# One order of products for both Strassen stages, and GpSimd adding branch A to the left token half of branch B

**Profile.** How to read it: one execution, slowest core, us unless ns; L and a number is a source line. 1 busy time by engine, 2 the same in 40 slices (tenths; PEclk the granted TensorE clock), 3 DMA queues, 4 the chain that set the end, 5 groups by cost and what they waited for, 6 DMA issues and landing times.

```text
span 1281.8 us, 23601 instructions
## 1 busy us (share of the span) xinstructions
PE 1234.7 (96%) x9260; PEld 1179.4 (92%) x9260; DVE 754.8 (59%) x1441; ACT 544.1 (42%) x1167; POOL 365.6 (29%) x195
## 2 busy tenths in 40 slices
PE   5999999999999999999999999999998999897998
PEld 5999999999999999899999999999997999896785
DVE  6666758574656665634344266666667347789322
ACT  6554544535363643621212355555555444434211
POOL 1231212232231312122212111111116488853300
PEclk9999999999999999999999999999998999998999
DMA  6212120312212121133245511111602471314231
GB/s 203 69 36 68 35 82 18 82 35 71 70 41 68 35 66 36 50 101 99 66 133 184 162 34 33 33 33 33 147 4 77 152 167 34 102 68 147 83 119 38
DMA packets 147181, 99.82 MB, mean 78 GB/s; under 512 B 39025, under 2 KB 135106, under 8 KB 146850
## 3 DMA queue, kind: packets, MB, share of 16 engines
q1 hardware_dynamic: 147122, 99.04, 26.5%
HBM read 76.83 MB, written 23.20 MB: 78 GB/s over the span
## 4 chain that ended last, share of the span: by engine, by line
PE 43%; DVE 8%; POOL 3%; ACT 3%; issue 2%; POOLq 0%; ACTq 0%; DVEq 0%
PE pj L1296 24%; PE pj L1511 4%; PE pj L1711 3%; DVE scores L2040 2%; PE ps_e L1711 1%; POOL R L776 1%; PE ps_a L1585 1%; PE ps_a L1550 1%; DVE scores L2059 1%; PE ps_e L1585 1%; ACT scores L1109 1%; POOL w_l L770 1%; PE pj L1312 1%; PE ps_a L1711 1%; PE ps_e L1511 1%
## 5 line engine op out<-in xcount | busy, mean ns | idle before, releaser
L1296 PE MATMUL pj<-xn_h,w_h 128*128 128x352 f32 x1344 | 440.5, 328 | 0.1
L1296 PE MATMUL pj<-xn_h,w_l 128*128 128x352 f32 x1344 | 432.8, 322 | 0.0
L1296 PE MATMUL pj<-xn_l,w_h 128*128 128x352 f32 x1344 | 431.9, 321 | 0.0
L724 POOL TENSOR_TENSOR w_l<-w_raw,w_h 128x1024 fp32r<-128x1024 f32 x66 | 164.6, 2495 | 615.1 <-ACT w_h L852 590.3
L1296 PEld LDWEIGHTS pj<-xn_h,w_h 128*128 128x128 f32 x1344 | 252.7, 188 | 6.8 <-issue 5.8
L1296 PEld LDWEIGHTS pj<-xn_l,w_h 128*128 128x128 f32 x1344 | 253.5, 189 | 0.3
L1296 PEld LDWEIGHTS pj<-xn_h,w_l 128*128 128x128 f32 x1344 | 252.7, 188 | 0.0
L852 ACT ACTIVATE w_h<-w_raw 128x1024 fp32r<-128x1024 f32 x64 | 67.5, 1054 | 66.7 <-PE pj L1296 53.2
L770 POOL TENSOR_TENSOR w_l<-R,w_h 128x512 fp32r<-128x512 f32 x44 | 65.6, 1496 | 62.2 <-ACT w_h L1065 62.1
L1511 PE MATMUL pj<-xn_h,w_h 128*128 128x264 f32 x208 | 62.1, 298 | 2.7 <-POOL w_l L770 2.7
L1511 PE MATMUL pj<-xn_h,w_l 128*128 128x264 f32 x208 | 61.3, 295 | 0.0
(11 more groups left out here) (523 smaller groups left out, 2777.5 us busy)
## 6 DMA issues: line engine op xcount, KB each, us to landing
w_raw<-in_w_in_dram SPq DMA_DIRECT2D x116, 256.0 KB, 3.8
t_d<-t_h SPq DMA_DIRECT2D x32, 132.0 KB, 1.9
t_d<-t_l SPq DMA_DIRECT2D x32, 132.0 KB, 1.9
mg_d<-mg SPq DMA_DIRECT2D x2, 2112.0 KB, 9.8
xn_h<-t_d SPq DMA_DIRECT2D x4, 1056.0 KB, 5.3
xn_l<-t_d SPq DMA_DIRECT2D x4, 1056.0 KB, 7.4
hb<-mg_d SPq DMA_DIRECT2D x4, 1056.0 KB, 5.3
x_t<-in_x_prompt_dram SPq DMA_DIRECT2D x8, 512.0 KB, 8.3
```

Of the source, the lines that this page charges most:

```text
L724: g.tensor_tensor(w_l[p][:], w_raw[p][:], w_h[p][:].bitcast(F32), ALU.subtract).then_inc(w_lo_ready, 1)
L1296: mm = nc.tensor.matmul(pj[g][:, 0:W], w[:, kt, :], x[:, kt, span(g)], start=(kt == 0 and m == 0), stop=(kt == KT - 1 and m == 2))
```

**Starting point.**

| what | value |
|---|---|
| median of 3 runs | 1286.03 us (1285.82 to 1289.93) |
| profiled execution, its own time | 1283.65 us |
| its span | 1281.8 us |
| busy TensorE, VectorE, ScalarE, GpSimd | 96%, 59%, 42%, 29% |
| chain that ended last | TensorE 43%, VectorE 8%, GpSimd 3%, ScalarE 3% |

**Reference program.**

```python
def decoder_layer(x, hgrn_fn, swa_fn, norm_in, w_in, lb, a_gnorm, b_sinks, w_pa, w_pb, w_out):
    xn = rmsnorm(x, norm_in)
    qa, fa, ia, za, qb, kb, vb, zb, ga, gb = in_projection(xn, w_in)
    ...
    ha = oa.reshape(B, T, A_VW) * jax.nn.silu(za.astype(jnp.float32))
    ob, ck, cv = swa_fn(qb, kb, vb, b_sinks)
    hb = ob * jax.nn.silu(zb.astype(jnp.float32))
    pa = jnp.einsum('btc,cd->btd', ha.astype(x.dtype), w_pa)
    pb = jnp.einsum('btc,cd->btd', hb.astype(x.dtype), w_pb)
    merged = jax.nn.sigmoid(ga.astype(jnp.float32)) * pa + jax.nn.sigmoid(gb.astype(jnp.float32)) * pb
    y = x + jnp.einsum('btd,de->bte', merged.astype(x.dtype), w_out)
    return y.astype(x.dtype), S_new, ck, cv
```

**Modification.** Both stages take their products in the order 1, 2, 7, 6, 4, 5, 3. In the first stage product 3 thus comes last, adds onto what product 5 left in the banks, and its weights are made by `S4` in place of `V3`. GpSimd's sums move: in the first stage `S1` stands ahead of product 1, in the second `S1` alternates with product 1's remainders and `S2` with product 2's, and `S4` follows product 7's remainders in both. VectorE's token sums `pR1` to `pR4` move into the first stage, between its quarters. The loads of `w_pb` and of `w_out` wait for other steps, and two quarters of `w_out` get buffers of their own. The remainders of `w_out` move from GpSimd to VectorE, and the first four token tiles of the last product run the two passes with its high part first and the pass with its remainder after. GpSimd adds branch A to quarters 11 and 21 (the left token half), ahead of the remainders of products 5 and 3; VectorE still adds it to 12 and 22. The diff is cut; the lists of steps, which repeat these orders, and most of ScalarE's part, which follows them, are left out.

```diff
-GB_ORDER = [1, 2, 7, 6, 3, 4, 5]
-PB_ORDER = [1, 2, 7, 6, 4, 5, 3]
+ORDER = [1, 2, 7, 6, 4, 5, 3]
...
+        wo_rB = sb("wo_rB", [P, 4, 512], where=mg_area)
+        sb("mg_pad0", [P, 8 * 512], where=mg_area)
+        wo_rA = sb("wo_rA", [P, 4, 512], where=mg_area)
...
-        moving = {"g": {1: (0, 0), 2: (1, 0), 7: (0, 1), 6: (0, 0), 3: (1, 1), 4: (1, 0), 5: (0, 0)},
-                  "p": {1: (0, 1), 2: (1, 1), 7: (1, 0), 6: (0, 0), 4: (1, 1), 5: (0, 1), 3: (1, 1)}}
+        moving = {"g": {1: (0, 0), 2: (1, 0), 7: (0, 1), 6: (0, 0), 4: (1, 0), 5: (0, 0), 3: (1, 1)},
+                  "p": {1: (0, 1), 2: (1, 0), 7: (0, 0), 6: (1, 1), 4: (1, 0), 5: (0, 1), 3: (1, 1)}}
...
             load_sums(1)
-            sp.wait_ge(pool_done, when(pool, "gV3_3"))
+            sp.wait_ge(pool_done, when(pool, "gL6_3"))
             load_pb("11")
-            load_pb("12")
             sp.wait_ge(pool_done, when(pool, "gL4_3"))
             load_pb("22")
             sp.wait_ge(pool_done, when(pool, "gL5_3"))
             load_pb("21")
+            sp.wait_ge(pool_done, when(pool, "gL3_3"))
+            load_pb("12")
 
             def load_ma(c):
...
-            sp.wait_ge(dve_done, when(dve, "m11_3"))
-            load_wo("A")
-            sp.wait_ge(dve_done, when(dve, "m21_3"))
+            sp.wait_ge(pool_done, when(pool, "pL5_3"))
+            load_wo("A")
+            sp.wait_ge(pool_done, when(pool, "pL3_3"))
...
             def combine(step, into, a_, b_, op):
                 g.tensor_tensor(into, a_, b_, op).then_inc(pool_done, pool.tick(("gb" if step in pool.names["gb"] else "pb", 0), step))
 
-            def sums(stage, j):
-
-                g.wait_ge(r_loaded["21"], 64 if stage == "g" else 192)
-                g.wait_ge(r_loaded["22"], 64 if stage == "g" else 192)
+            def first_sum(stage, j):
+
+                for a_ in ("21", "22"):
+                    g.wait_ge(r_loaded[a_], 64 if stage == "g" else 192)
                 combine(f"{stage}S1_{j}", R_of("21", j), R_of("21", j), R_of("22", j), ALU.add)
+
+            def second_sum(stage, j):
+
                 g.wait_ge(pool_done, when(pool, f"{stage}S1_{j}"))
                 combine(f"{stage}S2_{j}", R_of("11", j), R_of("21", j), R_of("11", j), ALU.subtract)
 
...
-                combine(f"gV3_{j}", ring(v_l, j), R_of("12", j), R_of("11", j), ALU.subtract)
-
-            in_ring = lambda j: ring(v_l, j)
-            for j in each:
-                low_of("g", 1, j, R_of("11", j))
-            for j in each:
+            def thirds_and_fourths(stage):
+
+                third(stage, 0)
+                for j in each:
+                    if j < 3:
+                        third(stage, j + 1)
+                    low_of(stage, 7, j, ring(v_l, j))
+                for j in each:
+                    combine(f"{stage}S4_{j}", R_of("12", j), R_of("12", j), R_of("11", j), ALU.subtract)
+
+            g.wait_ge(dve_done, dve.at(("swa6", 0), "n3"))
+            for j in each:
+                first_sum("g", j)
+            low_of("g", 1, 0, R_of("11", 0))
+            low_of("g", 1, 1, R_of("11", 1))
+            second_sum("g", 0)
+            second_sum("g", 1)
+            low_of("g", 1, 2, R_of("11", 2))
+            low_of("g", 1, 3, R_of("11", 3))
+            low_of("g", 2, 0, R_of("12", 0))
+            g.wait_ge(dve_done, dve.at(("swa_l", 0), "n3"))
+            low_of("g", 2, 1, R_of("12", 1))
+            for j in (2, 3):
+                second_sum("g", j)
                 low_of("g", 2, j, R_of("12", j))
-                sums("g", j)
-            third("g", 0)
-            for j in each:
-                if j < 3:
-                    third("g", j + 1)
-                low_of("g", 7, j, in_ring(j))
+            thirds_and_fourths("g")
             for j in each:
                 low_of("g", 6, j, R_of("11", j))
-            fourth(0)
-            for j in each:
-                if j < 3:
-                    fourth(j + 1)
-                low_of("g", 3, j, in_ring(j))
             for j in each:
                 low_of("g", 4, j, R_of("22", j))
                 low(f"pB11_{j}", tile_of(xn_l, (0, 1), j), tile_of(hb, (0, 0), j), tile_of(xn_h, (0, 1), j))
             for j in each:
                 low_of("g", 5, j, R_of("21", j))
-                low(f"pB21_{j}", tile_of(xn_l, (1, 1), j), tile_of(hb, (1, 0), j), tile_of(xn_h, (1, 1), j))
-
-            for j in each:
+            for j in each:
+                low(f"pB21_{j}", tile_of(xn_l, (1, 0), j), tile_of(hb, (1, 0), j), tile_of(xn_h, (1, 0), j))
+            for j in each:
+                low_of("g", 3, j, R_of("12", j))
+
+            for j in each:
+                first_sum("p", j)
                 low_of("p", 1, j, R_of("11", j))
             for j in each:
                 low_of("p", 2, j, R_of("12", j))
-                sums("p", j)
-            third("p", 0)
-            for j in each:
-                if j < 3:
-                    third("p", j + 1)
-                low_of("p", 7, j, in_ring(j))
+                second_sum("p", j)
+            thirds_and_fourths("p")
+            def add_mg(c, j):
+                g.wait_ge(ma_loaded[c], 16)
+                g.wait_ge(dve_done, when(dve, f"e{c}_{2 * j + 1}"))
+                combine(f"a{c}_{j}", G_of(c)[:, j, :], G_of(c)[:, j, :], ma_of(c, j), ALU.add)
+
             for n, a_ in ((6, "11"), (4, "22"), (5, "21"), (3, "12")):
-                if n == 5:
+                if n in (5, 3):
                     for j in each:
-                        combine(f"pS4_{j}", R_of("12", j), R_of("12", j), R_of("11", j), ALU.subtract)
+                        add_mg({5: "11", 3: "21"}[n], j)
                 for j in each:
                     low_of("p", n, j, R_of(a_, j))
-            for x in "ABCD":
-                low(f"wo{x}", wo_part(x, 1), wo_part(x, 2), wo_part(x, 0))
-
         @block.scalar
...
             def high_mg(c, j):
-                a.wait_ge(dve_done, when(dve, f"a{c}_{j}"))
+                if c[1] == "1":
+                    a.wait_ge(pool_done, when(pool, f"a{c}_{j}"))
+                else:
+                    a.wait_ge(dve_done, when(dve, f"a{c}_{j}"))
                 high(f"m{c}_{j}", mg_rows(xn_h, c, j), G_of(c)[:, j, :])
 
-            a.wait_ge(pe_done, when(pe, "pP6_7"))
+            def high_wo(x):
+                a.wait_ge(wo_loaded[x], 16)
+                high(f"wo{x}", wo_part(x, 0), wo_raw[x])
+
             for j in each:
                 high_of("p", 5, j)
+                if j == 2:
+                    a.wait_ge(pe_done, when(pe, "pP4_7"))
                 high_mg("11", j)
-            a.wait_ge(pe_done, when(pe, "pP4_7"))
-            for j in each:
-                high_raw(f"pB22_{j}", (1, 1), j, (1, 1))
+            high_wo("A")
             for j in each:
                 high_of("p", 3, j)
                 high_mg("21", j)
-
-            def high_wo(x):
-                a.wait_ge(wo_loaded[x], 16)
-                high(f"wo{x}", wo_part(x, 0), wo_part(x, 2))
-
-            high_wo("A")
             high_wo("B")
             a.wait_ge(pe_done, when(pe, "pP3_7"))
+            high_wo("C")
+            high_wo("D")
             for c in ("12", "22"):
                 for j in each:
                     high_mg(c, j)
-            high_wo("C")
-            high_wo("D")
...
+            t.wait_ge(t_loaded[4], 32)
             for i in subs:
                 t.wait_ge(dve_done, when(dve, f"gU2_{i}"))
-                product("g", 3, i, eight[i])
-            t.wait_ge(t_loaded[4], 32)
-            for i in subs:
-                t.wait_ge(dve_done, when(dve, f"gP3_{i}"))
                 product("g", 4, i, eight[i])
             t.wait_ge(t_loaded[1], 32)
             for i in subs:
                 t.wait_ge(dve_done, when(dve, f"c21_{i}"))
                 product("g", 5, i, eight[i])
+            for i in subs:
+                t.wait_ge(dve_done, when(dve, f"c22_{i}"))
+                product("g", 3, i, eight[i], start=False)
 
             t.wait_ge(pool_done, when(pool, "pB11_3"))
             for i in subs:
-                t.wait_ge(dve_done, when(dve, f"c22_{i}"))
+                t.wait_ge(dve_done, when(dve, f"c12_{i}"))
                 product("p", 1, i, eight[i])
             t.wait_ge(pool_done, when(pool, "pB21_3"))
             for i in subs:
...
 
-            def token_tile(n, m, kt):
+            def token_tile(n, m, kt, passes=((0, 0), (1, 0), (0, 1))):
 
                 r = tile_rows(n)
                 cols = slice(n * P, n * P + r)
-                passes = ((xn_h, 0), (xn_h, 1), (xn_l, 0))
-                for i, (x, lo) in enumerate(passes):
-                    mm = nc.tensor.matmul(bank_of(n, m)[0:r, :], x[:, kt, cols], wo_rhs(m, lo, kt),
-                                          start=(kt == 0 and i == 0), stop=(kt == KT - 1 and i == 2))
-                if kt == KT - 1:
+                for x, lo in passes:
```

(171 more changed lines are left out.)

14 lines of the change are left out of this document (3 added, 11 removed).

**Estimate beforehand.** TensorE was taken to set the time at the end, idle only at Strassen handovers; 22 us recoverable, minus 3 us of new waiting and some gap left, gave about 20 us less: 1266 us, range 1257 to 1277.

**Effect.** Change in run time: -0.58%.

The changed kernel takes 1277.53 us (median of 10 runs, 1275.51 to 1282.75), the kernel before 1285.28 us (10 runs): a ratio of 0.9942 with a 95% interval of 0.9925 to 0.9959. It is faster by 7.8 us, where 20 us were forecast, and lies 0.5 us above the range. The profiled execution of the changed kernel took 1282.75 us, about 5 us above its median, and was late by as much when the second stage's product 6 began (1107.53 us here, 1102.68 us in a later trace of a program that is the same up to there), so the two spans, 1281.8 and 1280.9 us, show less than the gain.

What follows compares the result with a forecast made beforehand.

Steps and rivals of the forecast that it cites:

- the two old gaps: Second Strassen stage's handovers: 5.63 us idle TensorE from GpSimd's sums and remainders, 7.72 us from w_out remainders; spreading and moving work closes them.
- The room: TensorE between 1080 and 1200 us: 17.4 us idle plus 4.6 us of low clock, 22 us that better feeding could return.
- The forecast's sum: Whole kernel: 22 minus 3 us of new waiting minus some gap left, so about 20 us less.
- the count of new waiting: Second stage: nothing added on TensorE's path, but 2 us for GpSimd's eight branch-A sums and 1 us for loads.
- The forecast's strongest rival: Second stage: GpSimd's eight sums hold products 5 and 3 by 10 us each, clock falls, 1290 us; slower given 0.05.

**Why the prediction was right in its sign and wrong in its size.**

The main cause: the change removes the two old gaps of TensorE at the handovers, of 5.63 and 7.72 us, and opens a new one of 15.9 us ahead of product 3, the last of the second Strassen stage. There ScalarE stood 22.5 us for a load with product 3's weights behind it, and VectorE, slowed by GpSimd, was late behind that. The idle time of TensorE from 1080 to 1200 us stayed the same, 17.4 us before and 17.5 us after. The kernel gained 7.8 us all the same (1285.28 to 1277.53 us), and by the traces most of that came from a place that the forecast did not count.

- **The room was there.** The forecast read 17.4 us of idle TensorE and about 4.6 us of low clock from the handovers, 22 us in all. With the load of w_out's part A (the first quarter of the last product's weights) issued earlier and GpSimd's eight branch-A sums left out, the kernel took 1260.82 us beside 1285.68 us of the kernel before, 24.9 us less (ratio 0.9794). In the traces 18.8 us of it lie between a matmul near 1006 us, shown below, and the end. That run does less work, so it is a bound and not a version of the kernel.
- **The forecast's sum** was a little high by its own terms: 22 less 3 of new waiting, less some gap left, is at most 19 us and not 20, and 0.17 of the two busy times is 4.5 us and not 4.6.
- **The two old gaps went as forecast.** With GpSimd's sums spread and VectorE's token sums moved into the first stage, the 5.63 us became 0.03 us; the two moves were not tried apart. With w_out's remainders on VectorE at 2.28 us each, and the passes without remainders first, TensorE ran on from product 3 into the last product without idling.
- **The step that failed** is the count of new waiting: nothing added on TensorE's path but 2 us for GpSimd's eight sums and 1 us for loads, which were to start earlier. These 3 us were 15.9 us of waiting, and the restart at a low clock besides: between 1159 and 1166 us the mean granted clock was 0.57, near the lower of the levels of 1.2 and 2.4 GHz, after TensorE had stood still, and product 3's first two eighths took 2.98 and 2.42 us in place of 1.45 each. That is 2.5 us more.

```profile
1159.00:1166.00 7.00, 6.01 (x31) 6.05 (x32) 6.90 (x9) 3.05 (x6) 5.34 (x4) 0.57 0.02 4
```

- **One hold is program order.** The change rounds part A of w_out on ScalarE ahead of product 3's weights, and ScalarE waited 22.5 us for its load. The load did not start earlier: it stood on the queue behind another one, which waited for VectorE, and was issued 3.8 us after product 5's end, in the kernel before 3.4 us ahead of it. Moving ScalarE's instruction behind product 3's weights gave 1272.02 us, moving the load ahead on the queue 1270.89 us, and in either the gap was 7.9 us. The forecast did not ask what stands behind a load, nor what stands ahead of it.
- **The second hold is VectorE, made late by GpSimd beside it.** With the load moved ahead and the sums on GpSimd, VectorE ended product 3's token remainders at 1146.8 us, the four of them in 6.87 us; with the sums left out as well, in 2.56 us, and the gap was 0.5 us. The two holds overlap: with the sums left out alone, the gap was still 10.6 us, ended by ScalarE, and the kernel took 1270.93 us.
- **The sums are not all of VectorE's lateness.** It had one more cause, by the trace: the change puts GpSimd's fourth sums (`S4`) right ahead of the remainders of product 6, eight instructions without a pause, and one token remainder of VectorE beside them took 11.8 us. In the kernel before the longest took 1.82 us. VectorE's first sum on product 6 thus came 10.0 us after that product's first eighth had ended, in the kernel before 1.4 us after it, and from there VectorE had no pause up to the sum that product 3 waits for. With the sums left out it was in time all the same; whether it would have with the 11.8 us taken away in their place was not tried.

```profile
1099.80 11.82 DVE L2169 TENSOR_TENSOR xn_l<-hb,xn_h 128x528 fp32r<-128x528 f32 x1 [4.38 <-ACT xn_h L1081]
1100.97 5.05 POOL L782 TENSOR_TENSOR R<-R 128x512 f32<-128x512 f32 x4
1105.98 5.07 POOL L776 TENSOR_TENSOR w_l<-R,w_h 128x512 fp32r<-128x512 f32 x4
1111.42 1.38 POOL L776 TENSOR_TENSOR w_l<-R,w_h 128x512 fp32r<-128x512 f32 x1 [0.36 <-ACT w_h L1081]
```

- **What moving the sums was worth.** With the sums back on VectorE and the load ahead the kernel took 1267.89 us: VectorE does the eight sums itself and is no later for it, ready 1.3 us after product 5's end. The gap of 5.5 us that was left there was, by the trace, ScalarE's wait for part A again. So with the load ahead, the move of branch A's sums was not shown to save anything, and the rest of the change, with the load ahead, gains 17.8 us. The sums on VectorE with the load where the change put it, or with part A's rounding behind product 3's weights, were not tried.
- **A gain that was not forecast:** around 979 us, in the last attention step beside the first stage's first products, TensorE's longest wait for VectorE's softmax fell from 4.3 to 1.5 us, with GpSimd's first sums moved out of that stretch. From one and the same point near 855 us to the second matmul shown, the changed kernel's trace took 3.9 us less, and from there to the end as long as before, 275.9 and 276.1 us; 1.6 us of the latter are not in a later trace that is the same up to product 6. So most of what was gained lies ahead of 1006 us. This is read from the traces and was not tried alone.

```profile
978.83 0.66 PE L1575 MATMUL ps_c<-ident,scores 128*128 128x128 f32 x4 [4.26 <-DVE scores L2040]
1005.88 0.40 PE L1650 MATMUL ps_e<-PT,v_tk 32*64 32x128 f32 x2 [0.82 <-ACT w_h L1065]
```

```profile
978.93 0.65 PE L1597 MATMUL ps_c<-ident,scores 128*128 128x128 f32 x4 [1.51 <-DVE scores L2066]
1004.85 0.40 PE L1672 MATMUL ps_e<-PT,v_tk 32*64 32x128 f32 x2 [0.82 <-ACT w_h L1081]
```

- **The forecast's strongest rival** had GpSimd's sums hold products 5 and 3 by 10 us each in GpSimd's own queue, for 1290 us. Product 5 was held 0.64 us. Product 3 was held, but through ScalarE's wait and VectorE's slowness, which the rival did not name. It was right that the sums cost more than 2 us: with the load ahead, leaving them out took the time from 1270.89 to 1260.82 us.

The Trainium skill, "SBUF — State Buffer", section "Who interferes with whom", states that a VectorE instruction with two SBUF inputs contends with a GpSimd instruction that reads SBUF. The trace agrees: the gate product with both inputs in SBUF took 0.43 us alone and 1.07 us beside GpSimd, while VectorE's subtraction with one input in PSUM took 0.42 us in both. "Perfetto Trace Analysis" of the Trainium skill, section "Optimizing Scalar/DVE Operations", says that moving work between VectorE and GpSimd might not help. The runs agree, with 1267.89 us for the sums on VectorE and 1270.89 us on GpSimd.

**What to carry to other kernels.**

When a change moves loads and elementwise work between engines, walk each in-order engine once more: for every wait on a load, ask what stands behind it in that engine's program, and what stands ahead of the load on its queue. Work with two SBUF inputs that moved from VectorE to GpSimd was not taken off VectorE here, as both ran at once; price VectorE's own neighbours at their duration beside GpSimd, and look for long runs of GpSimd without a pause. A gap that closes is a gain only when nothing later inherits it, so sum TensorE's idle time over the whole tail, not over the two old gaps.

**What the runs showed of the hardware that was not expected.**

- One token remainder of 128x528 on VectorE took 0.70 us with GpSimd idle (2.56 for four) and 1.77 us beside GpSimd's weight remainders (6.87 for four), which took 1.6 to 1.7 us each there and 1.3 us alone; both engines were slowed.
- Beside `S4` and the remainders of product 6 it was otherwise: GpSimd's eight instructions took 1.3 us each, as alone, and VectorE's one remainder took 11.8 us and ended 0.2 us after GpSimd's next instruction had begun, behind a pause of 0.36 us. The seven remainders that followed took 0.7 to 1.8 us each. All eight took 19.5 us in every run of this study that has the change, with GpSimd's sums or without. They cost TensorE only 0.3 to 0.4 us directly, and put VectorE 10 us behind. Why VectorE was held throughout in one case, and ran alongside in the other, stays open, and keeping the two apart was not tried.
